# Two-layer four-branch diffusion trunk: order of the GQA tiles, staging waits, a table load, the last rounding and two input loads

## The edit

Seven edits. In GQA the two key tiles go ahead of the queries in layer 0 and between them in layer 1, and both value tiles are spread through PSUM slot 2 instead of slots 2 and 3. The wait for the staging stores moves from ahead of head 0 to ahead of head 1 behind the scan, and falls away behind differential attention. VectorE no longer waits for the last key/value copies ahead of the scan. A one-element Exp follows the key copies, so that its table is loaded there. In the last layer ScalarE rounds the five last tiles of the merged sum and VectorE makes the rests alone. In the first layer's opening two of the six input tiles are asked for behind the second sine, the other four behind the third one ahead of the latent decays. In the diff, `...` stands where the ScalarE side takes over the same tile order.

```diff
@@ -38,6 +38,7 @@
 IN_DVE = 4
 SCAN_SILU = (1, 3)
 EARLY = 3
+FIRST_TILES = 2
 O_GDN, O_AB, O_GG, O_HY, O_HG = 0, 1536, 1552, 2064, 3600
 O_GQ, O_GK, O_GV, O_GQG = 4112, 4624, 4880, 5136
 O_DQ, O_DK, O_DV, O_DG, O_MG = 5648, 6160, 6672, 7184, 7696
@@ -74,6 +75,9 @@
     yield "next", 0, 0
     yield "next", 0, 1
     yield "inv", 0, 1
+
+
+GQA_TILES = ((4, 5, 0, 1, 2, 3, 6, 7), (0, 4, 1, 5, 2, 3, 6, 7))
 
 
 def opening(l):
@@ -274,7 +278,7 @@
                         s += [("w", first[o + 1] + P * m)]
             s += [("w", first[2] + P * j) for j in range(2, 4)]
         if b == "gqa":
-            s += [("w", O_GQ + P * j) for j in range(8)] + gates[:7]
+            s += [("w", O_GQ + P * j) for j in GQA_TILES[l]] + gates[:7]
         if b == "diff":
             s += [("w", O_DQ + P * j) for j in range(12)] + gates[:7]
         s += [("w", GATE_AT[b] + P * j) for j in range(SCAN_SILU[l] if b == "gdn" else 0, 4)] + gates[-1:]
@@ -630,6 +634,14 @@
 
             return [(h, q) for h in range(HEADS) for q in range(tiles(l == 0))]
 
+        def tile_at(l, diff, x):
+
+            return x if diff else GQA_TILES[l][x]
+
+        def value_slot(diff, x):
+
+            return 2 + x % 2 if diff else 2
+
         def keys(q):
 
             return (0, TOK) if q < LT else (LAT, TOK)
@@ -1517,14 +1529,14 @@
                 def after(j):
                     if j >= nqk:
                         ln.take("at_vc")
-                        spread(lambda t: pT[:, j % 2, t * P:(t + 1) * P], NT, 2 + j % 2, "at_vt", "at_vtok")
+                        spread(lambda t: pT[:, j % 2, t * P:(t + 1) * P], NT, value_slot(diff, j), "at_vt", "at_vtok")
                         return
                     if diff:
                         lend("at_qk")
                         return
                     lend("at_xw")
                     ln.take("at_sq")
-                    if j < 4:
+                    if tile_at(l, diff, j) < 4:
                         claim(7)
                         for t in range(tiles(full)):
                             last = pe.matmul(ps[:, 7, t:t + 1], prob[:, j % 2, t * P:(t + 1) * P], ones[:, 0:1],
@@ -1540,7 +1552,7 @@
                         lend("at_rs", 4, 5)
 
                 for j in range(nqk + (4 if diff else 2)):
-                    project(full or j >= 4, "at_vc" if j >= nqk else "at_xw" if diff else "at_sq")
+                    project(full or tile_at(l, diff, j) >= 4, "at_vc" if j >= nqk else "at_xw" if diff else "at_sq")
                     if j:
                         after(j - 1)
                 its = items(l)
@@ -1797,12 +1809,14 @@
                         if a == 1 and l == 0:
                             for dst, src in context_decays():
                                 act.dma_start(dst, src).then_inc(sems["ld_par"], 16)
+                            for i in range(FIRST_TILES):
+                                act.dma_start(acc_t[:, i, :], residual(l, i)).then_inc(sems["ld_h"], 16)
                         if a == 2 and l == 0:
                             act.dma_start(cst[:, 1:8, :], A["cst"][:, 1:8, :]).then_inc(sems["ld_c"], 16)
+                            for i in range(FIRST_TILES, NT):
+                                act.dma_start(acc_t[:, i, :], residual(l, i)).then_inc(sems["ld_h"], 16)
                             for dst, src in latent_decays():
                                 act.dma_start(dst, src).then_inc(sems["ld_h"], 16)
-                            for i in range(NT):
-                                act.dma_start(acc_t[:, i, :], residual(l, i)).then_inc(sems["ld_h"], 16)
                             act.dma_start(mask_f[:, :], A["masks"]).then_inc(sems["ld_h"], 16)
                     if kind == "ada":
                         ln.skip(1)
@@ -1901,6 +1915,7 @@
                 for h in range(HEADS):
                     ln.take("k_t")
                     ln.done(run(kT[:, h, :], slot(1 + h % 3)[:, 0:TOK], ACT.Copy), "k_t_ok")
+                run(bst[:, 0, 0, 0:1], eps, ACT.Exp)
 
             def gdn_scan(l):
                 def decays():
@@ -1978,7 +1993,7 @@
                         q_of(t + 1, 1)
                     yield
 
-            def out_norm(l, ss, w, evacs):
+            def out_norm(l, ss, w, evacs, staged):
                 n = HEADS * tiles(l == 0)
                 for _ in segs(l == 0):
                     next(evacs)
@@ -1986,9 +2001,10 @@
                 ln.done(run(ss[:, 1, 0:n], ss[:, 0, 0:n], ACT.Sqrt, scale=1.0 / HD, bias=eps), "on_sd")
                 for _ in evacs:
                     last = "the tiles behind the last round"
-                for i in range(2):
-                    act.wait_ge(gl_st[i], 16 * ((units[0] + 1 - i) // 2))
                 for h in range(HEADS):
+                    if staged and h == 1:
+                        for i in range(2):
+                            act.wait_ge(gl_st[i], 16 * ((units[0] + 1 - i) // 2))
                     ln.take("on_t")
                     ln.done(run(oT[:, h, 0:width(l == 0)], slot(2 + h % 2)[:, 0:width(l == 0)], ACT.Copy, scale=w),
                             "on_ok")
...
@@ -2136,7 +2152,7 @@
                     elif diff:
                         ln.done(run(pT[:, j % 2, 0:w], s[:, 0:w], ACT.Copy), "at_xw")
                     else:
-                        c = PAR_QN if j < 4 else PAR_KN
+                        c = PAR_QN if tile_at(l, diff, j) < 4 else PAR_KN
                         ln.done(run(pT[:, j % 2, 0:w], s[:, 0:w], ACT.Copy, scale=par[:, c:c + 1]), "at_xw")
                         ln.done(run(prob[:, j % 2, 0:w], s[:, 0:w], ACT.Square), "at_sq")
                     if j:
@@ -2196,6 +2212,9 @@
 
             def project_out(l):
                 full = l == 0
+                for k in range(EARLY, 0 if full else KT):
+                    act.wait_ge(sems["mg_acc"], KT * (4 * DEPTH - 1) + k + 1)
+                    ln.done(run(mixed(k, slice(0, LAT))[0], acc_f[:, k, 0:LAT], ACT.Copy), "wo_x")
                 for r in range(2 if full else 1):
                     for n in range(2):
                         ln.take("wo_gb")
@@ -2217,7 +2236,7 @@
                 gdn_project(l, evacs)
                 fence(ln, "act")
                 weave(l, gdn_scan(l), evacs, SCAN_PHASES, scan_tiles(l) - LAST_TILES - first_tiles(l))
-                out_norm(l, ssq, par[:, PAR_GN:PAR_GN + 1], evacs)
+                out_norm(l, ssq, par[:, PAR_GN:PAR_GN + 1], evacs, True)
                 fence(ln, "act")
                 merge(l, 0)
                 fence(ln, "act")
@@ -2230,7 +2249,7 @@
                 merge(l, 2)
                 fence(ln, "act")
                 evacs = attend(l, True)
-                out_norm(l, ass, lam[:, 6:7], evacs)
+                out_norm(l, ass, lam[:, 6:7], evacs, False)
                 fence(ln, "act")
                 merge(l, 3)
                 fence(ln, "act")
@@ -2530,8 +2549,7 @@
                         step(dve.reciprocal(ssq[:, 2:4, :], ssq[:, 2:4, :]))
                         ln.done(tt(kh, kh, ssq[:, 3, :].unsqueeze(2).broadcast_to([P, NT * HEADS, P]), ALU.mult),
                                 "k_norm")
-                ln.take("kv_tok", 4)
-
+                ln.due["kv_tok"] += 4
                 for d in range(2):
                     rq = ssq[:, 2, :].rearrange("p (t h) -> p t h", t=NT)
                     step(tt(dirs(gsc[:, 2, :], d), dirs(ec[:, 2 * d, :], d), rq, ALU.mult))
@@ -2832,13 +2850,14 @@
                 else:
                     step(dve.memset(asc[:, 0, :], 1.0))
                 for j in range(nqk):
-                    dst = (aq if j < 4 else ak)[:, j % 4, :]
-                    wide = full or j >= 4
+                    x = tile_at(l, diff, j)
+                    dst = (aq if x < 4 else ak)[:, x % 4, :]
+                    wide = full or x >= 4
                     ln.take("at_xw")
                     xw = pT[:, j % 2, :]
                     tmp = atok[:, 0, :]
                     tt(dst[:, 0:LAT], xw[:, 0:LAT], cos, ALU.mult)
-                    if wide and (diff or j < 4):
+                    if wide and (diff or x < 4):
                         dve.tensor_copy(dst[:, LAT:TOK], xw[:, LAT:TOK])
                     ln.take("at_sw", 32)
                     step(tt(tmp, prob[:, 2 + j % 2, 0:LAT], sin, ALU.mult))
@@ -2846,13 +2865,13 @@
                         ln.step(tt(dst[:, 0:LAT], dst[:, 0:LAT], tmp, ALU.add), "at_qk")
                         continue
                     step(tt(dst[:, 0:LAT], dst[:, 0:LAT], tmp, ALU.add))
-                    if j < 4:
+                    if x < 4:
                         ln.take("at_sum")
                         t = tiles(full)
-                        a = asc[:, 0, :].rearrange("p (t h) -> p t h", h=HEADS)[:, 0:t, j]
+                        a = asc[:, 0, :].rearrange("p (t h) -> p t h", h=HEADS)[:, 0:t, x]
                         ln.done(dve.tensor_copy(a, ps[:, 7, 0:t]), "at_qk")
                     else:
```

(15 more changed lines are left out.)

## What the kernel has to compute

```python
def reference(x, c, ctx, c_ctx, w_ada, ...):
    for l in range(DEPTH):                                   # DEPTH = 2
        mod_lat = (silu(c) @ w_ada[l] + b_ada[l]); mod_ctx = silu(c_ctx) @ w_ada[l] + b_ada[l]
        u_c, gate_c = adaln_modulate(h_ctx, mod_ctx); u_x, gate_x = adaln_modulate(h_lat, mod_lat)
        pc = split_proj(u_c @ w_in[l]); px = split_proj(u_x @ w_in[l])
        # branch a: gated DeltaNet scan over chunks, both directions, then RMS norm and silu gate
        # branch b: Hyena, long convolutions with a filter network (three sines)
        # branch c: GQA, 4 query heads over 2 shared key/value heads, RMS-normed q and k, rope
        k_all = concatenate([kgc, kgx]); v_all = concatenate([vgc, vgx])
        yc_x = sweep_blocks(lambda qb: gqa_attend(qb, k_all, v_all), q_lat) * silu(px['gqa_gate'])
        # branch d: differential attention, RMS norm, silu gate
        out_x = merge_branches((ya_x, yb_x, yc_x, yd_x), px['merge'], w_br[l], w_out[l])
        new_lat = post_norm(h_lat, gate_x * out_x, ln_g[l], ln_b[l])
        ...                                                  # the same for the context, layer 0 only
    return h_lat
```

## Baseline

| what | value |
|---|---|
| time, median of 3 runs | 2840.49 us (2833.88 to 2851.5) |
| profiled execution | 2844.39 us, span 2842.6 us, mean granted TensorE clock 0.978 |
| TensorE matmul busy | 2675.5 us, 94% |
| VectorE / ScalarE / GpSimd busy | 1595.5 / 1003.7 / 559.6 us |
| DMA | 250.97 MB, 88 GB/s over the span |
| chain that ended last, by engine | PE 74%, DVE 16%, ACT 4%, DMA 3%, issue 3% |

### Its profile

The page is one execution under the profiler, slowest core; times in us unless marked ns, Lnnn a source line. Parts: engine busy times, 40 slices in busy tenths (PEclk is TensorE's granted clock), DMA queues, the critical chain, the costliest instruction groups (busy, mean ns, idle before and its releaser), DMA issues.

```text
span 2842.6 us, 50275 instructions
## 1 busy us (share of the span) xinstructions
PE 2675.5 (94%) x21222; PEld 2134.1 (75%) x21222; DVE 1595.5 (56%) x2789; ACT 1003.7 (35%) x1635; POOL 559.6 (20%) x232
## 2 busy tenths in 40 slices
PE   7899999999999999999999989899899999999998
PEld 1388778788888888887787538777778787887776
DVE  4745776527654443435737764667638744452756
ACT  0335444322222243224532234454343334423531
POOL 0022000120113211321023412200031132232032
PEclk9899999999999999999999999999999999999999
DMA  8421000332222112220034552100053331231033
GB/s 247 148 76 47 20 19 26 110 112 97 82 95 76 60 53 99 87 82 27 33 117 146 191 191 70 46 25 25 25 185 111 109 111 56 97 119 60 23 119 111
DMA packets 95166, 250.97 MB, mean 88 GB/s; under 512 B 11010, under 2 KB 28804, under 8 KB 94432
## 3 DMA queue, kind: packets, MB, share of 16 engines
q1 hardware_dynamic: 84170, 219.56, 22.9%
q10 hardware_dynamic: 10774, 28.19, 2.8%
HBM read 205.12 MB, written 35.26 MB: 85 GB/s over the span
## 4 chain that ended last, share of the span: by engine, by line
PE 74%; DVE 16%; ACT 4%; DMA 3%; issue 3%; SPq 0%; ACTq 0%; DVEq 0%; POOL 0%
PE ps L971 18%; PE ps L972 17%; PE ps L973 17%; PE ps L1558 4%; PE ps L979 4%; PE ps L1111 2%; PE ps L1585 2%; DMA t_raw<-in_w_ada 2%; PE ps L988 2%; DVE t_gcv L2261 1%; PE ps L1000 1%; PE ps L1568 1%; PE ps L1582 1%; PE ps L1157 1%; PE ps L1065 1%
## 5 line engine op out<-in xcount | busy, mean ns | idle before, releaser
L932 POOL TENSOR_TENSOR t_wlo<-t_raw,t_whi 128x1024 fp32r<-128x1024 f32 x217 | 532.2, 2454 | 2212.1 <-ACT t_whi L1691 2212.1
L971 PE MATMUL ps<-t_u_hi,t_whi 128*128 128x512 f32 (+1 forms) x2368 | 866.2, 366 | 17.9 <-issue 5.6
L972 PE MATMUL ps<-t_u_lo,t_whi 128*128 128x512 f32 (+1 forms) x2368 | 837.0, 353 | 0.0
L973 PE MATMUL ps<-t_u_hi,t_wlo 128*128 128x512 f32 (+1 forms) x2368 | 833.1, 352 | 0.0
L1691 ACT ACTIVATE t_whi<-t_raw 128x1024 fp32r<-128x1024 f32 x235 | 248.4, 1057 | 801.7 <-PE ps L973 723.2
L971 PEld LDWEIGHTS ps<-t_u_hi,t_whi 128*128 128x128 f32 x2368 | 451.8, 191 | 91.1 <-issue 20.3
L973 PEld LDWEIGHTS ps<-t_u_hi,t_wlo 128*128 128x128 f32 x2368 | 449.5, 190 | 64.2
L972 PEld LDWEIGHTS ps<-t_u_lo,t_whi 128*128 128x128 f32 x2368 | 451.9, 191 | 57.2 <-issue 2.7
L2884 DVE TENSOR_REDUCE t_amx<-ps 128x1 f32<-128x768 f32 (+1 forms) x120 | 101.5, 846 | 152.0 <-PE ps L1558 151.4
L1762 ACT ACTIVATE t_grp<-ps 128x512 f32<-128x512 f32 (+2 forms) x236 | 104.1, 466 | 220.0 <-PE ps L988 102.8
L2261 DVE SCALAR_TENSOR_TENSOR t_gcv<-ps,t_par,t_gcv 128x511 f32<-128x511 f32 (+1 forms) x132 | 82.9, 628 | 107.4 <-ACT t_gcv L1762 103.5
(11 more groups left out here) (299 smaller groups left out, 3858.8 us busy)
## 6 DMA issues: line engine op xcount, KB each, us to landing
t_raw<-in_w_in SPq DMA_DIRECT2D x184, 512.0 KB, 3.6
t_raw<-in_w_ada SPq DMA_DIRECT2D x48, 512.0 KB, 4.3
t_raw<-in_w_br SPq DMA_DIRECT2D x32, 512.0 KB, 3.8
t_raw<-in_w_out SPq DMA_DIRECT2D x24, 512.0 KB, 3.9
t_sg<-gate_logits SPq DMA_DIRECT2D x28, 384.0 KB, 4.6
hs<-t_hstage ACTq DMA_DIRECT2D x20, 512.0 KB, 3.7
t_hring<-hs SPq DMA_DIRECT2D x20, 512.0 KB, 6.4
t_prob<-t_pT ACTq DMA_DIRECT2D x56, 128.0 KB, 2.1
```

Source lines behind the costliest of these rows:

```text
L932: pool.tensor_tensor(lo, raw[:, s % RAW, :], hi.bitcast(f32), ALU.subtract)\
L971: pe.matmul(o, lh, rh, start=first, stop=False)
L972: pe.matmul(o, lh, rl, start=False, stop=False)
L973: return pe.matmul(o, ll, rh, start=False, stop=last)
```

## Expected

TensorE, busy 94% of the span, was taken as the bound, its matmuls unchanged. GQA 6, staging 4, scan start 1, rounding 3 and opening 2 sum to 16 us; 14 were kept, giving 2826 us, range 2813 to 2839.

## On the chip

New time over old: 0.9917, so faster.

The changed kernel took 2815.08 us (median of 4, 2813.32 to 2818.96) against 2840.59 us before: 25.5 us less, ratio 0.9917, 95% interval 0.989 to 0.9945. The predicted 2826 us lay within 0.4%, inside the range 2813 to 2839.

The account below looks back on a forecast made before the run.

Parts of the forecast that it names:

- main claim: Whole kernel: no matmul goes away; only idle time ahead of a few matmuls and slower clock behind some gaps can be won.
- The clock stood there with 2 us: Layer 0's GQA: transposes behind the gate wait took 1.42 us against 0.84 in layer 1; about 2 us may go.
- the 4.4 us counted for GQA: GQA, both layers: the 2.22 us wait of the second value tile's transposes behind a gate evacuation goes, 2 x 2.2.
- the opening's 2: Opening: TensorE waits 6.21 us for modulation weights; two input tiles asked for earlier win 1 to 3 us, counted 2.
- the step of the forecast that this wait can go without a new one: GQA: with a query last and the value tile in another slot, the 2.22 us wait per layer should go.
- Staging, 4 us: Norms: stores hold ScalarE's first copy 0.81 to 1.08 us in two rows shown, of four such places; TensorE waits: 4.
- Scan start, 1 us: Scan's start: TensorE waits 1.49 us for exponentials; the earlier table moves them about 0.5 us a layer: 1.
- Rounding, 3 us: Last rounding: TensorE idles 4.36 us for VectorE's rest; ScalarE rounding leaves VectorE half the work; counted 3.
- The fear that GpSimd's next weight rest would be the new wait: Last rounding: the next weight rest from GpSimd comes soon after, so only 3 of 4.36 us were counted.
- The way to the other side: Input tiles delay modulation weights 8 us, keys first hold ScalarE and query tiles 10 us: near 2844 us, slower than before.

## Looking back

### Why the prediction was right, and where its sum was off

The forecast was 2826 us, 14 us faster; measured were 25.5 us, and 17.3 us when both kernels ran side by side on one chip in a later session. The direction, the range and "within 1%" held. Its main claim held as well: no matmul goes away, and the gain is idle time ahead of a few matmuls and the slower clock near such gaps. Two terms of the sum were mis-sized, one in each direction. The clock stood there with 2 us, for one place in layer 0's GQA, and about 13 us came. Idle time made up the rest, some 14 us, and about 9 us came at the places of the change: the 4.4 us counted for GQA came to nothing, and nothing can be seen of the opening's 2. That the total still lay in the range is partly luck, since the clock made up for the idle time that did not come.

The main cause of the measured outcome has two halves: about 13 us of clock and about 9 us of idle time.

- **Clock.** Span times one minus the mean granted clock fell from 57 us (34 executions of the kernel before) to 42 us (10 of the changed one), 15 us; side by side on one chip it was 57.9 ± 1.4 and 42.7 ± 2.5 us. In the two traces 87% of the loss difference falls where TensorE works (17.9 of 20.5 us between first and last matmul), so about 13 us of time are won, estimated from that share. That the change as a whole does it is shown by these many executions. What one gap pays is not. With one part put back, the clock right behind the old wait was 0.81 at the rounding, 0.83 and 0.66 at the GQA waits of the two layers and 0.72 at layer 1's scan norm, but 1.00 at both norms of differential attention, where the trace before had 0.86 and 0.66. So a gap that came back had the lower clock behind it in some of these single profiles and not in others. The loss of each such kernel was between the two: 49 us with the staging waits back, 47 to 48 us with the rounding, the loads or the GQA part back. Each is 1.5 (loads) to 2.8 (staging, GQA) standard errors over the changed kernel's 42.5 us, and how much one gap costs in clock stays open.
- **Idle time.** The traces have 14.9 us less TensorE idle time. Only about 8.8 us of it stand at places of the change: rounding 4.4, the four norms 3.6, scan start 0.8, GQA 1.8 less in layer 0 and 1.8 more in layer 1. Of the rest, 3.3 us are the opening, where profiles with the same loads differ by more, and 2.8 us stand elsewhere. The 13 us of clock and these 8.8 us make 22 us, inside the intervals of both measured gains (16 to 31 us in the first result, 11 to 23 us side by side).

The Trainium skill, "TensorE: Matmul & The Clock Gate", Part 1, says that, for a kernel on one core, the clock is granted at half or full rate only, and that the place of a change varies between runs of one kernel. The traces agree: every low stretch is at 0.5, and two profiles of the changed kernel, with the same idle time, lost 42 and 54 us.

Point by point, as forecast and as measured:

- *GQA, 4.4 us of idle time and 2 us of clock.* In layer 0 the 2.22 us wait for a late gate evacuation went, and with it 1.8 us of idle time in all. The lower clock behind it, 6.8 us in the trace before, was gone in both profiles of the changed kernel, but one of them has 3.4 us elsewhere in this stage. Counted over the 582 matmuls from its first projection on, the stage took 102.2 and 103.7 us for 106.6. In layer 1 the same step failed: a key between queries puts its 4.95 us reciprocal ahead of a query's small copy on VectorE, and TensorE waited 3.30 us for that copy. The stage's 672 matmuls took 132.1 us for 128.6; with layer 1's old order put back alone, 129.9. In that run the value tile's other slot had taken away the 2.22 us wait, but the scores then waited 3.0 us instead of 0.95: the step of the forecast that this wait can go without a new one failed there. The whole GQA part put back cost 3.0 us, within the noise.
- *Staging, 4 us.* The four store waits, 0.81, 1.14, 0.81 and 1.08 us, went but for 0.16 us, and TensorE's idle time at the four norms fell by 3.6 us; at the differential norm of layer 1 its wait fell from 2.08 to 0.90 us. Putting them back cost 0.33% ± 0.27% by the ratios, 9 us by the medians, which may be more than the waits.
- *Scan start, 1 us.* The matmul that waited 1.49 us in layer 1 waits 0.71 us; in layer 0, 0.72 instead of 0.74. That is 0.8 us; no run put these edits back alone. The Trainium skill, "ScalarE: Activation LUTs", What ACT_TABLE_LOAD costs, gives 1.283 us for a load and 1.38 us for a drain. The load agrees (1.28 us at 1818.28 us in a profile of the changed kernel); the next instruction starts at 1819.57 us, so no drain shows behind it.
- *Rounding, 3 us.* All of the 4.36 us went. The fear that GpSimd's next weight rest would be the new wait did not come true: the matmul started 0.24 us behind the one before it, like its neighbours. With VectorE rounding again, TensorE waited 4.44 us there and the kernel took 2822.54 us, 0.20% more by the ratios.
- *Opening, 2 us.* The 6.21 us wait near 74 us was traded for others, 3.98 us near 53 us among them. With the loads put back alone the opening took 140.6 us; six profiles with the changed loads have 139.4 to 142.3 us. No gain of this edit can be seen in the opening; the whole kernel with the loads back took 2818.94 us, 3.9 us over the changed one's first result, which its interval (0.9935 to 0.9978) does not tell apart from the changed kernel's 0.9941.
- *The way to the other side* named queries held up behind keys, 10 us. That happened, in layer 1 alone and at a third of the size.

### What to carry to other kernels

When a change takes away several short waits of TensorE, add up the granted clock over many executions before and after; here it paid at least as much as the idle time did, and one trace could not have told it from one execution's luck. When a change reorders tiles, compare a stage from its first matmul to a point behind the last reordered one: the same count of matmuls taken from the middle of the stage is other work in the new order. A long VectorE instruction should not be moved ahead of a short one that frees a PSUM bank: in layer 1 that cost 1.8 us more idle time than the reorder won. Read an opening that fights for DMA bandwidth from several profiles: with the same loads, its idle time ranged over 28.0 to 33.8 us.

### What was not expected of the hardware

Two executions of one kernel with the same 143.4 to 143.5 us of TensorE idle time had 78.5 and 105.8 us at the lower clock between first and last matmul, and spans of 2811.5 and 2824.6 us. The clock alone moves the time by 0.5% there, as much as any edit of this change.
